# The SSM bias of prior inputs is added by GpSimd instead of by matmuls, and the head of the kernel is reordered

## The chip, the cores and the metric

The kernel runs as one program on 8 cores of one Trainium2 chip. Every core computes 128 rows of the output on its own, from its own window of the input; the cores exchange nothing. The time is the device time of the slowest core in microseconds (us). The profile is one execution, and its page shows the slowest core, core 7.

## The reference, cut to what matters

The reference is one transformer-like layer over 1024 tokens of width 1024. The change touches its first stage only, the input projection and the state-space (S5) branch:

```python
z = x @ w_in + b_in                      # su = 512 columns of z, ff = 8 columns
fq, fk, fv, ff, su, cq, ck, cv, g_fox, g_ssm, g_ca = jnp.split(z, ...)
cum = cumsum(log_sigmoid(ff))            # forgetting attention
xr = einsum('bsgc,gpc->bsgp', ug, bbr)   # S5: ug is su in groups of 16 channels
_, _, hr, hi = associative_scan(..., (a_r, a_i, xr, xi))
y = einsum(hr, c_re) - einsum(hi, c_im) + d * su
```

Attention, gates, cross-attention and the gated feed-forward part follow and are not touched. All results are float32.

## The kernel before, in words

Each core holds a window of `NX` = 1026 tokens in SBUF with the model dimension on the partitions, in `KD` = 8 tiles of 128 rows. 896 of the tokens (`PRIOR`, 7 blocks of 128) come before the core's own 130. A float32 product is made of three products in a faster format: x and w are each split into a high part (`XH`, `WH`: written by ScalarE) and a low part (`XL`, `WL`: written by VectorE as the difference), and TensorE accumulates xh*wh, xh*wl and xl*wh.

`BLOCKS` lists the work of the first stage in order: blocks 0 to 6 are the prior inputs `UTOK` of the S5 branch, first half of the channels; 7 to 10 are the same for the own tokens (`UOWN`); 11 to 17 are the prior inputs, second half; 18 to 25 are the keys of forgetting attention (two weight slots of four blocks each), and so on. `pe_first` computes blocks 0 to 6 side by side, tile by tile, while the 8 tiles of x and of the first weight slot arrive by DMA from SyncE's queue. Per tile it runs three groups of 7 products. It starts with 12 products on a constant tile (`ONES`), for nothing but activity. After the eighth tile `pe_su_bias` adds the bias: two products per block with the row of bias (`SUBH`, `SUBL`) and the row of valid flags (`VROWR`) on one partition, as the last of the block's accumulation. `pe_block` does the same at the end of each of the blocks 11 to 17. Between them are the forget logits (L566, 64 records in a trace) and the own blocks.

ScalarE empties each block from PSUM into `UTOK` (`act_block`) and splits the next weight slots. VectorE follows a list written out by hand: low parts of the tiles, in between small steps of the S5 rates on 128x16 tiles (`rates_in`, `angles`, `half_angles`, `first_step`, `doubled`), low parts of the second slot (`split_lo`), then the forget logits from PSUM (`FFB`, L1763), five further doublings, the discretised B and C matrices, the cumulative sum of the forget logits, the low parts of slot 2 (needed by block 18), the table of phases `VT` (`phases`, L1804 to L1816), the low parts of slot 3 (needed by block 22), the table `TT` (`table_rows`) and the low parts of slot 4. TensorE transposes `TT` after block 22 and 23, and `pe_prior` then multiplies the tables with `UTOK`.

GpSimd clears constants, issues 11 small loads once x tile 5 has arrived, then the load of the valid keys (`VK8`) and, once the cumulative sums are ready (`cum_ready`), their store; next on its queue is the scan of the own tokens, which begins at about 165 us. ScalarE's own queue issues the loads of the forget weights (`WFF`), the rates (`SP`), the flags (`VROW`) and the bias row (`SUB`) at the very start, and ScalarE waits for the rates behind x tile 0.

Of the kernel before, what the change touches and what calls it, by code (L numbers as in the profile page):

```python
# [26 lines left out]
P = 128  # L27
# [224 lines left out]
def hybrid_layer(nc, xT, x_own, memT, w_slots, w_ff, b_ff, b_cols, su_bias, valid_u, valid_k, fox_halo_mask,  # L252
                 ca_mask, ca_halo_mask, halo_on, g_row, b_row, back_count, lam_re, lam_im, log_dt, b_re, b_im, c_re, c_im,
                 ssm_d, rel, rel_halo, conv, ln_cols, cum_scratch, out):
    with ExitStack() as ctx:
# [41 lines left out]
        VROW, SUB = at("VROW", 203.25, PRIOR), at("SUB", 191.25, HALF)  # L297
        VROWR, SUBH, SUBL = at("VROWR", 161, PRIOR, F32R), at("SUBH", 193.25, HALF, F32R), at("SUBL", 164.5, HALF, F32R)
# [80 lines left out]
        sub_hi, sub_lo = sem("su_bias_hi"), sem("su_bias_lo")  # L379
# [4 lines left out]
        rates, bias_clear = sem("rates_loaded"), sem("bias_rows_cleared")  # L384
# [153 lines left out]
        def pe_su_bias(pe, j):  # L538

            _, _, a, b = BLOCKS[j]  # L540
            for part in (SUBH, SUBL):
                mm = pe.matmul(bank(block_bank(j))[:, 0:256], VROWR[:, P * b:P * b + P],
                               part[:, 256 * a:256 * a + 256], start=False, stop=(part is SUBL))
            mm.then_inc(blk_done, 1)

        def pe_first(pe):

            pe.wait_ge(wff_clear, 1)
            for _ in range(12):
                pe.matmul(bank(7)[:, 0:P], ONES[:, :], ONES[:, :], start=True, stop=True)  # L550
            for k in range(KD):
                for x_, w_, done in ((xh, wh, x_hi), (xh, wl, w0_lo), (xl, wh, x_lo)):
                    pe.wait_ge(done, k + 1)
                    for b in range(OUTER):
                        pe.matmul(bank(block_bank(b))[:, 0:256], x_[:, k, P * b:P * b + P], w0_slice(w_, k),  # L555
                                  start=(k == 0 and x_ is xh and w_ is wh), stop=False)
# [26 lines left out]
        def pe_block(pe, j):  # L583
# [6 lines left out]
            for k in range(KD):  # L590
                q, kk = 2 * s + k // 4, k % 4
                if kind in ("u", "fv", "cv"):
                    p0 = {"u": P * b, "fv": K0 + P * b, "cv": CA0 + (64 + P * (b - 1) if b else 0)}[kind]
                    w = slice(kk * 256, kk * 256 + 256)
                    for x_, w_ in ((xh, wh), (xh, wl), (xl, wh)):
                        mm = pe.matmul(dst[:, 0:256], x_[:, k, p0:p0 + P], w_(q)[:, w],  # L596
                                       start=(k == 0 and x_ is xh and w_ is wh),
                                       stop=(k == KD - 1 and x_ is xl and kind != "u"))
# [7 lines left out]
            if kind == "u":  # L606
                pe_su_bias(pe, j)
            else:
                mm.then_inc(blk_done, 1)
# [18 lines left out]
        def pe_prior(pe, t):  # L628
# [4 lines left out]
            pe.wait_ge(blk_free, SU_BLOCKS)  # L633
# [619 lines left out]
        def _(pool):  # L1253
            pool.memset(ONES[:, :], 1.0 / D)
            pool.memset(WF[:, :], 0.0).then_inc(wff_clear, 1)
            for rows_ in (VROWR, SUBH, SUBL):
                pool.memset(rows_[:, :].bitcast(F32), 0.0).then_inc(bias_clear, 1)
# [874 lines left out]
```

## Time and profile before

| what | value |
|---|---|
| median of the runs (3) | 611.44 us, lowest 611.07, highest 667.85 |
| the profiled execution | 610.51 us, span of the slowest core 608.7 us |
| spans of cores 0 to 7 | 606.6, 607.0, 606.7, 606.7, 605.0, 607.2, 607.8, 608.7 us |
| TensorE busy | 588.6 us, 97% of the span |
| VectorE busy | 338.0 us, 56% |
| ScalarE busy | 203.7 us, 33% |
| GpSimd busy | 92.9 us, 15% |
| chain that ended last | 87% on TensorE |

The span counts from a core's first instruction to its last; the device time is 1.8 us longer. TensorE's share is an average over stages: the places where it stands still are few, and most of them lie in the first 10 us and in the attention part.

### The profile page before, as it was taken

How to read it: one execution, taken by the hardware profiler on the slowest of the kernel's cores; microseconds unless marked ns; L12 is line 12 of the kernel's file. 1: busy time of each engine (PE TensorE's matmuls, PEld its weight loads, DVE VectorE, ACT ScalarE, POOL GpSimd, SP SyncE). 2: the span in 40 equal slices, each digit the busy share in tenths (PEclk: the TensorE clock that was granted, in tenths of full speed). 3: DMA queues.
4: the chain of work that ended last, by engine and by line, in shares of the span. 5: the costliest groups of instructions: out<-in, count | busy, mean ns of one | idle time of the engine just before them, and what ended most of it. 6: DMA issues, size and time to landing. Idle time of an engine off the chain costs nothing.

```text
span 608.7 us, 11818 instructions; the slowest of 8 cores (605.0 to 608.7 us)
## 1 busy us (share of the span) xinstructions
PE 588.6 (97%) x4907; PEld 554.2 (91%) x4907; DVE 338.0 (56%) x916; ACT 203.7 (33%) x410; POOL 92.9 (15%) x160
## 2 busy tenths in 40 slices
PE   6999999999999999999999999999999989999994
PEld 6989887899999999987888989999899979999994
DVE  2879992465767664123641636442612277546894
ACT  4638214212122211233552634330523232113670
POOL 3300000000044466302312620000101010000000
PEclk7999999999999999999999999999999998999999
DMA  7812212010210324599996865999584996999201
GB/s 221 243 51 93 72 26 114 0 70 3 67 40 34 105 74 144 166 303 310 305 341 220 285 209 165 312 342 338 174 289 144 301 331 238 285 293 307 82 1 36
DMA packets 19610, 108.56 MB, mean 178 GB/s; under 512 B 3346, under 2 KB 4914, under 8 KB 8420
## 3 DMA queue, kind: packets, MB, share of 16 engines
q1 hardware_dynamic: 15408, 97.01, 48.1%
q0 software_dynamic: 3568, 10.73, 6.6%
q8 instruction: 39, 0.64, 0.4%
q14 instruction: 15, 0.12, 0.1%
q10 hardware_dynamic: 580, 0.06, 0.1%
HBM read 107.23 MB, written 0.56 MB: 177 GB/s over the span
## 4 chain that ended last, share of the span: by engine, by line
PE 87%; issue 5%; DVE 3%; ACT 2%; DMA 1%; POOLq 0%; POOL 0%; DVEq 0%; SPq 0%
PE PS L518 29%; PE PS L596 17%; PE PS L604 13%; PE PS L1621 7%; PE PS L1140 5%; PE PS L555 4%; PE PS L791 2%; PE PS L805 2%; PE PS L638 1%; PE PS L853 1%; PE PS L579 1%; DMA RAW<-in_w_slots 1%; PE PS L675 1%; PE PS L688 1%; PE PS L857 1%
## 5 line engine op out<-in xcount | busy, mean ns | idle before, releaser
L518 PE MATMUL PS<-XF,RAW 128*128 128x130 f32 (+1 forms) x704 | 80.8, 278 | 2.6 <-DVE HP L2019 2.6
L518 PEld LDWEIGHTS PS<-XF,RAW 128*128 128x128 f32 x704 | 80.5, 194 | 3.0 <-DVE HP L2019 2.8
L596 PE MATMUL PS<-WH,XH 128*128 128x256 f32 x280 | 80.3, 287 | 0.0
L596 PE MATMUL PS<-WL,XH 128*128 128x256 f32 x280 | 78.6, 281 | 0.0
L596 PE MATMUL PS<-WH,XL 128*128 128x256 f32 x280 | 78.5, 281 | 0.0
L518 PE MATMUL PS<-XRES,RAW 128*128 128x130 f32 x512 | 60.0, 276 | 0.0
L518 PEld LDWEIGHTS PS<-XRES,RAW 128*128 128x128 f32 x512 | 58.3, 190 | 1.2 <-issue 1.0
L596 PEld LDWEIGHTS PS<-WH,XH 128*128 128x128 f32 x280 | 52.8, 188 | 2.3 <-ACT VC L617 0.4
L596 PEld LDWEIGHTS PS<-WL,XH 128*128 128x128 f32 x280 | 52.7, 188 | 0.0
L596 PEld LDWEIGHTS PS<-WH,XL 128*128 128x128 f32 x280 | 52.7, 188 | 0.0
L604 PE MATMUL PS<-XH,WH 128*128 128x512 f32 (+1 forms) x128 | 46.6, 364 | 0.0
L604 PE MATMUL PS<-XH,WL 128*128 128x512 f32 (+1 forms) x128 | 46.0, 360 | 0.0
L604 PE MATMUL PS<-XL,WH 128*128 128x512 f32 (+1 forms) x128 | 46.0, 359 | 0.0
L899 DVE CUSTOM_DVE_ANT_0 SB<-PS,MB 128x1024 f32<-128x1024 f32 (+1 forms) x16 | 16.4, 1025 | 32.5 <-PE PS L791 17.2
L497 DVE TENSOR_TENSOR WKL<-RAW,WKH 128x1024 fp32r<-128x1024 f32 x16 | 18.9, 1221 | 17.5 <-ACT WKH L490 17.4
L604 PEld LDWEIGHTS PS<-XH,WH 128*128 128x128 f32 x128 | 24.1, 188 | 3.3
L604 PEld LDWEIGHTS PS<-XH,WL 128*128 128x128 f32 x128 | 24.1, 188 | 2.8
L604 PEld LDWEIGHTS PS<-XL,WH 128*128 128x128 f32 x128 | 24.1, 188 | 2.7
L739 POOL TENSOR_TENSOR YG<-T 128x130 f32<-128x130 f32 x16 | 7.7, 479 | 122.7 <-DVE T L704 122.6
L1178 DVE TENSOR_TENSOR WDL<-RAW,WDH 128x1024 fp32r<-128x1024 f32 (+1 forms) x24 | 25.8, 1128 | 0.0
L1140 PE MATMUL PS<-WDH,HPH 128*128 128x256 f32 x88 | 25.0, 284 | 0.0
L1518 ACT ACTIVATE GL<-CV 128x128 f32<-128x128 f32 x22 | 6.8, 310 | 54.1 <-DVE CV L2012 54.1
(386 smaller groups left out, 1270.5 us busy)
## 6 DMA issues: line engine op xcount, KB each, us to landing
RAW<-in_w_slots SPq DMA_DIRECT2D x87, 1024.0 KB, 7.8
XRAW<-in_xT SPq DMA_DIRECT2D x8, 513.0 KB, 8.6
MB<-cum_scratch POOLq DMA_DIRECT2D x8, 512.0 KB, 16.2
MB<-in_rel POOLq DMA_DIRECT2D x8, 320.0 KB, 8.4
RAW<-in_w_slots SPq DMA_DIRECT2D x8, 128.0 KB, 9.9
MRAW<-in_memT POOLq DMA_DIRECT2D x1, 1024.0 KB, 19.0
XRES<-in_x_own POOLq DMA_DIRECT2D x1, 520.0 KB, 6.7
GROW<-in_g_row POOLq DMA_DIRECT2D x1, 512.0 KB, 10.2
```

The lines of the kernel that those rows point to most:

```text
L497: dve.tensor_tensor(WKL[HOME[n]][:, c], RAWS[HOME[n]][:, c], WKH[i % 2][:, c].bitcast(F32), ALU.subtract).then_inc(mem_lo, 1)
L518: mm = pe.matmul(dst[:, f, t], w[:, c0:c0 + P], x[:, k, t], start=(k == 0), stop=(k == nk - 1))
L555: pe.matmul(bank(block_bank(b))[:, 0:256], x_[:, k, P * b:P * b + P], w0_slice(w_, k), start=(k == 0 and x_ is xh and w_ is wh), stop=False)
L596: mm = pe.matmul(dst[:, 0:256], x_[:, k, p0:p0 + P], w_(q)[:, w], start=(k == 0 and x_ is xh and w_ is wh), stop=(k == KD - 1 and x_ is xl ...
L604: mm = pe.matmul(dst[:, 0:n], w_(q)[:, w], x_[:, k, p0:p0 + n], start=(k == 0 and i == 0), stop=(k == KD - 1 and i == 2))
L739: pool.tensor_tensor(YG[:, g:g + OWN], t4(0), t4(1), ALU.add).then_inc(yadd, 1)
L791: mm = pe.matmul(PS[:, c0:c0 + w], q[r, p, HALO:OWN], keys[r, p, k0 + c:k0 + c + w], start=True, stop=(kind != "fox" or not last))
L805: mm = pe.transpose(turn_bank(u, g)[:, i * P:(i + 1) * P], src[:, col:col + P], IDN[:, :])
L899: dve.tensor_tensor_reduce(prob_tile(u)[:, 0:n], PS[:, c0:c0 + n], bias, 1.0, LOWEST, ALU.add, ALU.max, MX[:, b:b + 1]).then_inc(s_sum, 1)
L1140: mm = pe.matmul(dst, hp_tile(x, k), w, start=(k == 0 and i == 0), stop=(k == FF_TILES - 1 and i == 2))
L1178: dve.tensor_tensor(WDL[HOME[q // 2]][:, c0:c0 + w], raw_piece(q)[:, 0:w], WDH[d % WD_RING][:, 0:w].bitcast(F32), ALU.subtract).then_inc(w ...
L1621: mm = pe.matmul(dst[:, f, :], a, b, start=(k == 0 and t == 0), stop=(k == KD - 1 and t == 2))
```

## The change

Four edits. (1) The bias of the prior inputs is no longer part of TensorE's accumulation: the 28 products of `pe_su_bias` go, with the clearing and splitting of their rows. GpSimd loads the bias row into all partitions (`SUBB`) and the flags as a column per block (`VCOL`), and for each of the 14 blocks multiplies 256 bias columns by the flag (`SUBM`) and adds them to `UTOK` after ScalarE has written it: `bias_inputs(0)` behind the 11 small loads, `bias_inputs(1)` behind the store of the cumulative sums. `pe_prior` waits for all 14. (2) The products on the constant tile are 22 instead of 12. (3) The load of the forget weights is issued behind x tile 1, and their copy is made behind tile 7. (4) The first step of the rates is taken behind tile 1 instead of tile 0, the second behind tile 2, and `doubled(1)` behind the last tile instead of behind tile 6.

```diff
-        def pe_su_bias(pe, j):
-            _, _, a, b = BLOCKS[j]
-            for part in (SUBH, SUBL):
-                mm = pe.matmul(bank(block_bank(j))[:, 0:256], VROWR[:, P * b:P * b + P],
-                               part[:, 256 * a:256 * a + 256], start=False, stop=(part is SUBL))
-            mm.then_inc(blk_done, 1)
...
-            for _ in range(12):
+            for _ in range(22):
                 pe.matmul(bank(7)[:, 0:P], ONES[:, :], ONES[:, :], start=True, stop=True)
...
-            pe.wait_ge(sub_hi, 2)
-            pe.wait_ge(sub_lo, 1)
-            for j in range(OUTER):
-                pe_su_bias(pe, j)
...
-            pe.wait_ge(blk_free, SU_BLOCKS)
+            pe.wait_ge(u_biased, 2 * NPB)
...
+            pool.dma_start(SUBB[:, :], su_bias.partition_broadcast(P)).then_inc(sub_loaded, 16)
+            with nc.allow_non_contiguous_dma("a column of flags per block of tokens"):
+                pool.dma_start(VCOL[:, :], valid_u.rearrange("o (n p) -> p (o n)", p=P)).then_inc(sub_loaded, 16)
+            def bias_inputs(a):
+                for j, (_, kind, half, b) in enumerate(BLOCKS):
+                    if kind == "u" and half == a:
+                        c = slice(256 * a, 256 * a + 256)
+                        n = NPB * a + b
+                        tmp = SUBM[:, n % 2 * 256:n % 2 * 256 + 256]
+                        if n >= 2:
+                            pool.wait_ge(u_biased, n - 1)
+                        pool.tensor_scalar(tmp, SUBB[:, c], VCOL[:, b:b + 1], None,
+                                           ALU.mult).then_inc(masked_bias, 1)
+                        pool.wait_ge(masked_bias, n + 1)
+                        pool.wait_ge(blk_free, j + 1)
+                        pool.tensor_tensor(utok[:, b, c], tmp, utok[:, b, c], ALU.add).then_inc(u_biased, 1)
+            pool.wait_ge(sub_loaded, 32)
+            bias_inputs(0)
             pool.wait_ge(blk_done, U1)
             pool.dma_start(VK8[0:8, :], valid_k).then_inc(vk_loaded, 16)
             pool.wait_ge(cum_ready, 1)
             pool.dma_start(cum_scratch, FFE[0:8, :]).then_inc(cum_out, 16)
+            bias_inputs(1)
...
-            act.dma_start(WFF[:, :], w_ff).then_inc(wff_loaded, 16)
...
-            act.wait_ge(wff_loaded, 16)
-            act.wait_ge(wff_clear, 1)
-            act.activation(wf[:, :, 0:8], v3(WFF, KD, 8), ACT.Copy).then_inc(wff_ready, 1)
...
-                if k == 0:
+                if k == 1:
                     act.wait_ge(rates, 48)
                     act.activation(spv(4), spv(2), ACT.Exp).then_inc(sa, 1)
+                    act.dma_start(WFF[:, :], w_ff).then_inc(wff_loaded, 16)
...
-            dve.wait_ge(sub_hi, 1)
-            dve.wait_ge(bias_clear, 3)
-            TT(SUBL[32:33, :], SUB[32:33, :], SUBH[32:33, :].bitcast(F32), ALU.subtract).then_inc(sub_lo, 1)
```

On GpSimd, between the small loads and the scan, the queue before holds (`VK` is the tile of valid keys, `YG` the first tile of the scan):

```order
30 L1278 DMA LNC<-in_ln_cols 128x32
31 L1280 DMA VK_93<-in_valid_k 8x1024 [waits block_done]
32 L1282 DMA cum_scratch<-FFE 8x1024 [waits cum_ready]
33 L739 TENSOR_TENSOR YG<-T_101 128x130 [waits scan_turned]
34 L740 TENSOR_TENSOR YG<-T_101 128x130
```

and of the change, the rows that repeat left out (rows 32 to 43 and 48 to 59 are six more such pairs each):

```order
27 L1263 DMA LNC<-in_ln_cols 128x32
28 L1264 DMA SUBB<-in_su_bias 128x512
29 L1266 DMA VCOL<-in_valid_u 128x7x1
30 L1277 TENSOR_SCALAR SUBM<-SUBB,VCOL 128x256 [waits su_bias_loaded]
31 L1281 TENSOR_TENSOR UTOK<-SUBM,UTOK 128x256 [waits block_copied,su_bias_masked]
...
44 L1286 DMA VK_93<-in_valid_k 8x1024 [waits block_done]
45 L1288 DMA cum_scratch<-FFE 8x1024 [waits cum_ready]
46 L1277 TENSOR_SCALAR SUBM<-SUBB,VCOL 128x256 [waits prior_inputs_biased]
47 L1281 TENSOR_TENSOR UTOK<-SUBM,UTOK 128x256 [waits block_copied,su_bias_masked]
...
60 L726 TENSOR_TENSOR YG<-T_99 128x130 [waits scan_turned]
```

Fourteen instructions now stand ahead of the load of the valid keys, and fourteen between the store of the cumulative sums and the scan.

On ScalarE, at the head, the queue before holds (`WF` holds the placed forget weights, `SP` the rates):

```order
1 L1365 DMA WFF<-in_w_ff 128x64
2 L1367 DMA SP<-in_lam_re 128x16
...
5 L1368 DMA VROW<-in_valid_u 1x896
6 L1369 DMA SUB<-in_su_bias 1x512
7 L1372 ACT_TABLE_LOAD [waits ff_weights_cleared]
8 L1372 ACTIVATE WF<-WFF 128x8x8 [waits ff_weights_loaded]
9 L1375 ACTIVATE WH<-RAW_106 128x256 [waits x_loaded0]
10 L1376 ACTIVATE XH<-XRAW 128x1026
11 L1379 ACTIVATE SP<-SP 128x16 [waits rates_loaded]
12 L1375 ACTIVATE WH<-RAW_106 128x256 [waits x_loaded1]
```

and of the change:

```order
4 L1376 ACT_TABLE_LOAD
5 L1376 ACTIVATE WH<-RAW_104 128x256 [waits x_loaded0]
6 L1377 ACTIVATE XH<-XRAW 128x1026
7 L1376 ACTIVATE WH<-RAW_104 128x256 [waits x_loaded1]
8 L1377 ACTIVATE XH<-XRAW 128x1026
9 L1380 ACTIVATE SP<-SP 128x16 [waits rates_loaded]
10 L1381 DMA WFF<-in_w_ff 128x64
11 L1376 ACTIVATE WH<-RAW_104 128x256 [waits x_loaded2]
```

The wait for the rates has moved one tile back, and the load of the forget weights stands behind it.

## Rows read from the trace of the kernel before

**Rows 1.** The page, part 1: busy us, share of the span, instructions.
```profile
PE 588.6 (97%) x4907; PEld 554.2 (91%) x4907; DVE 338.0 (56%) x916; ACT 203.7 (33%) x410; POOL 92.9 (15%) x160
```

**Rows 2.** Timeline of core 7, 0 to 32 us: start, us, engine, line, op.
```profile
1.25 4.78 PE L550 MATMUL PS<-ONES 128*128 128x128 f32 x24 [1.25 <-POOL WF L1255]
...
9.58 1.86 PE L555 MATMUL PS<-WH,XH 128*128 128x256 f32 x7 [3.55 <-ACT XH L1376]
...
17.19 0.99 PE L555 MATMUL PS<-WH,XH 128*128 128x256 f32 x7
...
18.02 0.99 PE L555 MATMUL PS<-WL,XH 128*128 128x256 f32 x7
...
24.95 1.05 ACT L1376 ACTIVATE XH<-XRAW 128x1026 fp32r<-128x1026 f32 x1
...
30.46 0.68 DVE L1756 TENSOR_TENSOR SUBL<-SUB,SUBH 1x512 fp32r<-1x512 f32 x1
```

**Rows 3.** Core 7 by windows: length, busy us per engine, PEclk, DMA share, GB/s.
```profile
8.50:9.00 0.50, 0.00 (x0) 0.00 (x0) 0.39 (x1) 0.50 (x2) 0.00 (x0) 0.55 0.87 302
...
15.00:15.50 0.50, 0.50 (x5) 0.50 (x4) 0.50 (x1) 0.50 (x2) 0.00 (x0) 0.62 1.30 217
```

**Rows 4.** Core 3: its first product on x in the timeline, and a window.
```profile
8.56 1.30 PE L555 MATMUL PS<-WH,XH 128*128 128x256 f32 x7 [2.20 <-ACT XH L1376]
...
12.50:13.00 0.50, 0.50 (x5) 0.50 (x5) 0.50 (x1) 0.50 (x2) 0.00 (x0) 0.84 1.00 369
```

**Rows 5.** The chain that ended last, core 7, 0 to 60 us: start, us, what.
```profile
32.31 1.67 PE PS L542 x14
33.98 3.59 PE PS L566 x64
...
47.77 0.24 PE PS L542 x2
```

**Rows 6.** Timeline of core 7, 36 to 106 us, VectorE and TensorE.
```profile
37.70 2.00 DVE L1763 TENSOR_SCALAR FFB<-PS,DC 8x256 f32<-8x256 f32 x4 [2.62 <-issue]
...
62.46 2.34 DVE L443 TENSOR_TENSOR WL<-RAW,WH 128x1024 fp32r<-128x1024 f32 x2
...
67.16 0.48 PE L604 MATMUL PS<-XH,WH 128*128 128x512 f32 x1
...
85.62 2.36 DVE L443 TENSOR_TENSOR WL<-RAW,WH 128x1024 fp32r<-128x1024 f32 x2
...
89.57 0.40 PE L604 MATMUL PS<-XH,WH 128*128 128x512 f32 x1
...
90.10 2.28 DVE L1823 TENSOR_TENSOR TT<-MAGS,VT 128x2048 f32<-128x2048 f32 x1
...
95.17 1.04 PE L1557 MATMUL PS<-IDN,TT 128*128 128x128 f32 x8
...
105.28 0.99 PE L638 MATMUL PS<-UTOK,TJ 128*64 128x112 f32 x16 [0.84 <-ACT TJ L1416]
```

**Rows 7.** Timeline of core 7, VectorE and GpSimd, 168 to 345 us.
```profile
168.55 0.41 POOL L747 TENSOR_TENSOR HH<-P 128x130 f32<-128x130 f32 x1 [0.85 <-DVE P L724]
...
176.17 2.57 DVE L443 TENSOR_TENSOR WL<-RAW,WH 128x1024 fp32r<-128x1024 f32 x2
...
176.33 1.33 POOL L747 TENSOR_TENSOR HHX<-P 128x130 f32<-128x130 f32 x1 [1.30 <-DVE P L724]
...
320.14 1.54 POOL L1327 TENSOR_TENSOR MB<-MB,CAM 128x640 f32<-128x640 f32 x1 [5.98 <-DMA MB<-in_rel]
...
337.51 4.03 POOL L1327 TENSOR_TENSOR MB<-MB,CAM 128x640 f32<-128x640 f32 x2 [0.98 <-DVE SB L917]
...
338.91 3.72 DVE L478 TENSOR_TENSOR ML<-MRAW,MH 128x1024 fp32r<-128x1024 f32 x2 [1.48 <-ACT MH L472]
```

**Rows 8.** Timeline of core 7, GpSimd, 20 to 106 us.
```profile
27.24 0.54 POOL L1278 DMA_DIRECT2D LNC<-in_ln_cols  x1
...
62.82 0.54 POOL L1282 DMA_DIRECT2D cum_scratch<-FFE  x1 [17.07 <-DVE FFE L1833]
```

More of the change, by code:

```diff
@@ L383, in hybrid_layer @@
         w0_hi, w0_lo, w_hi, w_lo = sem("w_first_hi"), sem("w_first_lo"), sem("w_hi"), sem("w_lo")
-        rates, bias_clear = sem("rates_loaded"), sem("bias_rows_cleared")
+        rates = sem("rates_loaded")
         pair_done, pr_act, pr_dve = sem("pair_done"), sem("pair_emptied_by_act"), sem("pair_emptied_by_dve")
@@ L554, in pe_first @@
                     for b in range(OUTER):
-                        pe.matmul(bank(block_bank(b))[:, 0:256], x_[:, k, P * b:P * b + P], w0_slice(w_, k),
-                                  start=(k == 0 and x_ is xh and w_ is wh), stop=False)
-            pe.wait_ge(sub_hi, 2)
-            pe.wait_ge(sub_lo, 1)
-            for j in range(OUTER):
-                pe_su_bias(pe, j)
+                        last = k == KD - 1 and x_ is xl
+                        mm = pe.matmul(bank(block_bank(b))[:, 0:256], x_[:, k, P * b:P * b + P], w0_slice(w_, k),
+                                       start=(k == 0 and x_ is xh and w_ is wh), stop=last)
+                        if last:
+                            mm.then_inc(blk_done, 1)
             pe.wait_ge(wff_ready, 1)
@@ L597, in pe_block @@
                                        start=(k == 0 and x_ is xh and w_ is wh),
-                                       stop=(k == KD - 1 and x_ is xl and kind != "u"))
+                                       stop=(k == KD - 1 and x_ is xl))
                 else:
@@ L605, in pe_block @@
                                        start=(k == 0 and i == 0), stop=(k == KD - 1 and i == 2))
[L606 to L609, printed above, removed]
+            mm.then_inc(blk_done, 1)
         def act_block(act, j):
@@ L1255, in _ @@
             pool.memset(WF[:, :], 0.0).then_inc(wff_clear, 1)
-            for rows_ in (VROWR, SUBH, SUBL):
-                pool.memset(rows_[:, :].bitcast(F32), 0.0).then_inc(bias_clear, 1)
             pool.memset(IDN[:, :], 0.0)
@@ L1387, in _ @@
                     act.activation(spv(12), spv(10), ACT.Sin).then_inc(sa, 1)
-            act.wait_ge(sub_loaded, 32)
-            act.wait_ge(bias_clear, 3)
-            act.activation(SUBH[32:33, :], SUB[32:33, :], ACT.Copy).then_inc(sub_hi, 1)
-            act.activation(VROWR[32:33, :], VROW[32:33, :], ACT.Copy).then_inc(sub_hi, 1)
+            act.wait_ge(wff_loaded, 16)
+            act.wait_ge(wff_clear, 1)
+            act.activation(wf[:, :, 0:8], v3(WFF, KD, 8), ACT.Copy).then_inc(wff_ready, 1)
             for q in range(2, RING):
@@ L1743, in _ @@
                    ALU.subtract).then_inc(x_lo, 1)
-                if k == 0:
+                if k == 1:
                     rates_in()
@@ L1751, in _ @@
                     first_step()
[L1752 to L1756 removed]
+            doubled(1)
             for q in range(2, RING):
```

11 lines of the change are left out of this document (3 added, 8 removed).

## Prediction

> **What bounds the kernel.** I read the page first: TensorE is busy 97% of the span [rows 1], so whatever leaves its queue in the first stage counts in full, unless another engine then sets the pace. So I read the head of the slowest core in the timeline, then the chain of waits up to 60 us, then the timeline of VectorE against TensorE up to 106 us, to see how late VectorE's results are when TensorE asks for them. Last I looked in later stages for what happens when GpSimd and VectorE compute at the same time, because the change makes them do that where the kernel before does not.
>
> In the head TensorE runs the constant products from 1.25 to 6.03 us, stands still for 3.55 us, and starts on x at 9.58 [rows 2]. During the pause the granted clock falls from 2.4 to 1.2 GHz (0.55 in the window at 8.5) and it is back only in the window at 15.0, which shows 0.62 [rows 3]. After that a group of 7 products takes 0.83 us, from 17.19 to 18.02 [rows 2]. The tiles of x end their part at 32.31, the 14 bias products take 1.67, the forget logits 3.59 [rows 5].
>
> VectorE is the second thing to see. It waits 2.62 us for the forget logits, starts on them at 37.70, and from there works almost without a pause. It delivers the low parts of slot 2 at 64.80, and TensorE begins block 18 at 67.16; the low parts of slot 3 at 87.98, and block 22 begins at 89.57; the table at 92.38, and its transposes begin at 95.17 [rows 6]. TensorE never waits there, but the slack is only 2.4, 1.6 and 2.8 us. What takes more than that from VectorE lands on TensorE.
>
> **The change, part by part.** The sum is made for the profiled execution, 610.5 us (span 608.7 and 1.8 around it); the median of the runs, 611.4, lies 0.9 above it.
>
> *The head.* 24 records in 4.78 us are 12 products of 0.40 us [rows 2]; 22 of them end at 1.25 + 8.8 = 10.0, 0.4 later than x is ready. No pause, so I take it that the clock stays high. TensorE alone would finish the 24 groups at 10.0 + 24 x 0.83 = 29.9. But tile 6 is copied only at 24.95 + 1.05 = 26.0 [rows 2], because its data come late, and six groups follow: 26.0 + 5.0 = 31.0. I see no reason for the data to come earlier. So the stage ends at 31.0 instead of 32.3: **minus 1.3**, of the 2.8 that the clock alone would give (half of the stretch from 9.6 to about 15.2 [rows 3]). The rates are waited for one tile later; that frees ScalarE for tile 1, but tile 6 decides, so I cost it at nothing. If it were not covered, it could only help.
>
> *The bias products.* Fourteen behind x: **minus 1.67**. Two in each of seven blocks, 0.24 a block [rows 5]: **minus 1.7**, on TensorE alone. VectorE loses the split of the bias row, 0.68 [rows 2], and its ready time before the logits moves from 35.1 to 34.4; the logits then end at 31.0 + 3.6 = 34.6. So VectorE's long list starts 3.0 earlier, TensorE reaches block 22 4.7 earlier, at 84.9, and VectorE has its low parts at 87.98 - 3.0 = 85.0. With nothing else the two meet there, and the kernel would gain **4.6**. The slack of 1.6 is used up exactly.
>
> *The loads.* Two more loads on GpSimd's queue, behind the one issued at 27.24 [rows 8]: one has 896 single numbers. I take the bias to be there at 34 to 37 us. Nobody on TensorE waits for it; the fourteen instructions of the second half start behind the store of the cumulative sums, at 62.8 before and about 60 now, and must be done before the first product with the tables, at 105.28 before [rows 6, 8]. Some 12 us of work in 40: no wait there. The valid keys are loaded behind the first fourteen, at about 48; VectorE needs them only just ahead of that store.
>
> *GpSimd's 28 instructions against VectorE.* This is where I choose. Before, GpSimd's timeline shows only loads and stores between 6 and 165 us. Where both compute later, they exclude each other. The split L478 of two instructions takes 3.72 us beside the adds of L1327, where the same work alone takes 2.36 [rows 6, 7]: VectorE lost 1.36 to one add, whose length alone is 1.54 [rows 7]. The adds lost too, 4.03 for two. With the short add of 130 columns (0.41 alone) the split L443 takes 2.57 [rows 7]: 0.21 lost, and the add itself stretched to 1.33. Between 0.41 at 130 columns and 1.54 at 640 lies 0.69 at 256, and the loss lies 0.2 below the length, 0.5. VectorE's list in question is mostly instructions of 0.2 us chained by semaphores, which leave gaps; I take 0.45 for an add. For the flag multiply no row exists. It reads one tensor instead of two; its loss lies between 0 and the add's 0.5, and I take 0.15, since at 0.4 us of length it would resemble the short add (0.21). Sum: 14 x 0.45 + 14 x 0.15 = **8.4 us**, half of it ahead of block 18, half ahead of block 22. The bounds are 0 and 28 x 0.5 = 14.
>
> The Trainium skill, "SBUF — State Buffer", section "Who interferes with whom", says that a VectorE instruction with two SBUF inputs and a GpSimd instruction that reads SBUF hold a shared pair exclusively, for the whole instruction. By that rule an add would cost its full 0.69, and the fourteen alone 9.7; rows 7 show 0.2 less per add, and I go by the rows.
>
> *TensorE then.* Block 18: VectorE's low parts come at 64.8 - 3.0 + 4.2 = 66.0, TensorE is there at 67.2 - 4.7 = 62.5 and waits 3.5 us. Block 22: they come at 85.0 + 8.4 = 93.4; TensorE arrives at 66.0 + 22.4 (four blocks, 67.16 to 89.57) + about 2 for a clock that fell = 90.4 and waits 3. It restarts at 93.4 where it did at 89.57: **plus 3.8**. All behind hangs on TensorE and moves along. After a pause the clock costs something: on core 3 a pause of 2.20 us was enough for half clock until the window at 12.5 [rows 4], some 1.7 lost; on core 7 it was 2.8. The loss before block 22 hides in the wait; the one behind counts. I take **plus 1.6**.
>
> Sum: 610.5 + 3.8 + 1.6 = 615.9; 616.
>
> **Rivals.** *The two engines do not get in each other's way here.* VectorE's instructions are short, and much of their 0.2 us may not need SBUF at all. For it: in rows 7 the loss is always below the add's length. Against it: no row shows an add beside a two-input instruction at no loss. Then TensorE and VectorE meet at 85.0, and the time is 610.5 - 4.6 = 605.9. The point of decision is a total loss of 4.6 us: below it the kernel is faster.
>
> *VectorE loses far more.* The flag multiplies cost as much as the adds: 14 us. Block 22 starts at 99.0, plus 9.4, and the clock costs the full 2.8: 622.7. Were each of the 28 to cost a whole 0.69, it were 19.3 and 628. From 15 us of loss (block 22 at 100.0, plus 10.4, and 2.8 for the clock) the kernel is slower by over 2%. For it: VectorE's list has no pause that could absorb anything. Against it: a multiply of one tensor should be shorter than an add.
>
> *The head gains nothing*, because the tiles come no earlier, or because the 22 products end later than reckoned and hold up x on cores whose data are early. Then VectorE's list moves by 1.7 only, and everything ends 1.3 later: 617.2 with the forecast's other terms, 607.2 with the first rival's. That moves neither sign.
>
> **How the numbers follow.** Forecast (loss of 5 to 11 us, 610 to 620): 0.58. No collision, or less than 5 us (605.5 to 610): 0.27. Far more (over 620): 0.15. The time of the likeliest is 616. For 8 in 10 the range must take in most of the first rival and half of the second: 605.8 to 622; the forecast's own is 610 to 620. Two per cent is about what a measurement of this kernel can tell from no change: 12.2 us, so faster means under 599.2 and slower over 623.7. No case reaches 599.2: the full gain of clock and products is 2.8 + 3.4 us. Slower takes the upper part of the second rival, 0.09. Faster 0.01, the same 0.90.
>
> **What would show it.** The granted clock stays at 1.0 from 1 to 16 us, the last group on x ends near 31, no products with the bias. GpSimd busy with 28 instructions, at about 35 to 47 and 61 to 75 us, adds near 0.7 us or longer where they wait. The page's row for VectorE longer by about 8 us of busy time with the same instructions, chains of 0.2 us stretched in these windows. TensorE idle ahead of blocks 18 and 22, released by VectorE's low parts, with a dip in the clock behind each. I am wrong if VectorE's 8 doublings take as long as before while GpSimd adds, if TensorE has no pause at block 22, or if tile 6 or 7 of x arrives at another time than before by over a microsecond.

## Result and profile after

| | before | after |
|---|---|---|
| median of the runs, us | 611.32 (4, one of them 667.85) | 617.62 (4; 616.01 to 618.18) |
| profiled execution, us | 610.51 | 617.37 |
| span of the slowest core, us | 608.7 (core 7) | 615.6 (core 3) |

The ratio of the comparable runs is **1.011, 95% interval 1.009 to 1.013**: some 6.5 us slower, inside 2%. In some executions the cores of one die run at a lower clock for a long stretch; all times and ratios below leave these out, and what is read below from the profiles of experiments 7 and 8 lies ahead of that stretch, which begins in them at 75 us or later.

The page of after, parts 1, 2 and 4 (core 3), against [rows 1]:

```profile
PE 590.0 (96%) x4899; PEld 553.3 (90%) x4899; DVE 344.8 (56%) x915; ACT 202.4 (33%) x408; POOL 118.9 (19%) x187
...
PEclk9999897999999999999999999999999998999998
...
PE 76%; DVE 12%; issue 5%; DMA 2%; ACT 2%; SPq 1%; POOLq 0%; POOL 0%; DVEq 0%
```

TensorE lost 28 products with the bias and won ten constant ones, and is still 1.4 us longer busy: part of its work ran at half clock (the 8 and the 7 in the fifth and seventh slice). VectorE has one instruction less and 6.8 us more of busy time. GpSimd has 26 us more. The chain that ended last was 87% TensorE's before; now VectorE carries 12% of it.

TensorE's waits from 40 to 130 us, cores 3 and 7 (what waited, for what: us in total, times, longest):

```profile
PE PS L594 <- DVE WL L442: 6.8, 2, 3.5
...
PE PS L625 <- ACT TJ L1417: 0.8, 1, 0.8
...
PE PS L594 <- DVE WL L442: 5.1, 2, 3.1
```

The first line is new. It is there on all eight cores, 5.1 to 8.2 us in two waits; the kernel before has only the second. The two places in the timeline of core 3 (`L442` is the split to low parts, L443 before; `L594` the first product of blocks 18 and 22, L604 before), against [rows 6]:

```profile
35.71 2.01 DVE L1760 TENSOR_SCALAR FFB<-PS,DC 8x256 f32<-8x256 f32 x4
...
63.98 2.34 DVE L442 TENSOR_TENSOR WL<-RAW,WH 128x1024 fp32r<-128x1024 f32 x2
66.43 0.76 PE L594 MATMUL PS<-XH,WH 128*128 128x512 f32 x1 [3.21 <-DVE WL L442]
...
91.38 2.36 DVE L442 TENSOR_TENSOR WL<-RAW,WH 128x1024 fp32r<-128x1024 f32 x2
93.84 0.77 PE L594 MATMUL PS<-XH,WH 128*128 128x512 f32 x1 [3.55 <-DVE WL L442]
```

From the forget logits to the low parts of slot 3 VectorE's list takes 91.38 - 35.71 = 55.67 us; before it took 85.62 - 37.70 = 47.92 [rows 6]. I call this stretch *the list*; it is the number that most of the experiments are read by. Before, it is 47.83 to 47.93 on all eight cores; after, 54.86 to 56.18, mean 55.6.

What stretches it, 42 to 45 us of core 3, VectorE and GpSimd alone:

```profile
41.93 0.18 DVE L1732 TENSOR_TENSOR SP<-PRM 128x16 f32<-128x16 f32 x1
...
42.31 0.74 POOL L1281 TENSOR_TENSOR UTOK<-SUBM,UTOK 128x256 f32<-128x256 f32 x1
42.34 0.75 DVE L1735 SCALAR_TENSOR_TENSOR PRM<-PRM 128x16 f32<-128x16 f32 x1
43.02 0.92 POOL L1277 TENSOR_SCALAR SUBM<-SUBB,VCOL 128x256 f32<-128x256 f32 x1
43.13 0.41 DVE L1714 TENSOR_TENSOR SP<-PRM 128x16 f32<-128x16 f32 x1
43.46 0.17 DVE L1715 TENSOR_TENSOR SP<-PRM 128x16 f32<-128x16 f32 x1
...
44.03 0.74 POOL L1281 TENSOR_TENSOR UTOK<-SUBM,UTOK 128x256 f32<-128x256 f32 x1
44.09 0.73 DVE L1718 TENSOR_TENSOR PRM<-PRM,SP 128x16 f32<-128x16 f32 x1
```

A VectorE instruction of 0.18 us that starts just after an add ends with the add: 0.75 or 0.73, 0.55 lost. One that starts beside a flag multiply (L1277) takes 0.41, 0.23 lost; the others beside the same multiply take their 0.17 or 0.18. So the multiply is the longer instruction (0.92 against 0.74) and here the cheaper one.

The clock, in windows of core 3, the last line of core 0 (length; PE, PEld, DVE, ACT, POOL busy; granted clock; DMA share; GB/s):

```profile
5.00:10.00 5.00, 3.44 (x30) 3.25 (x30) 0.99 (x2) 1.36 (x2) 0.00 (x0) 1.00 0.86 247
10.00:15.00 5.00, 4.87 (x41) 4.67 (x40) 3.63 (x8) 3.05 (x7) 0.00 (x0) 1.00 1.01 317
...
65.00:70.00 5.00, 3.57 (x10) 2.89 (x11) 4.44 (x16) 0.62 (x2) 4.83 (x5) 0.66 0.33 88
...
95.00:100.00 5.00, 5.00 (x14) 3.87 (x13) 5.00 (x4) 0.00 (x0) 0.00 (x0) 0.51 0.57 210
...
10.00:15.00 5.00, 4.98 (x29) 4.99 (x30) 4.47 (x8) 3.15 (x8) 0.00 (x0) 0.66 0.97 345
```

In the head of core 3 the clock is full throughout, where before it fell to half on this core too [rows 4]. That is not so on every core. TensorE pauses ahead of x for 1.96 us on core 0, 1.74 on core 4 and 1.88 on core 7, and on each of them the clock is at half for part of the window from 10 to 15 us, which shows 0.66; core 5 has such a dip from 23 us on. On core 3 the pause is 1.56 us and costs no clock. Before, the window from 5 to 20 us shows 0.77 on core 7, 0.89 on four cores and 1.00 on three.

It falls as well behind the two new waits. Behind that at block 18 it falls on seven cores (core 5 had waited only 2.24 us), but on core 4, which waited 3.38 us, it does not. Behind the second, core 3 makes 14 products in 5 us. Seven cores wait 3.24 to 4.80 us ahead of block 22 and all of them show a dip behind it: from the start of block 22 to the transposes they take 7.0 to 8.4 us, where the kernel before took 5.6 [rows 6]. Core 7, held up longer behind block 18, comes later to block 22, waits 2.00 us there, keeps its clock and takes 5.64; its span is 611.7.

### The profile page after: what moved, and what is told of

Read it like the earlier page. It is cut to its first block, busy times and chain, and to the rows that moved or that the text cites. A ratio compares the mean times of both kernels' runs of the same rounds, so it can differ in the third digit from the quotient of the medians.

```text
span 615.6 us, 11835 instructions; the slowest of 8 cores (611.6 to 615.6 us)
## 1 busy us (share of the span) xinstructions
PE 590.0 (96%) x4899; PEld 553.3 (90%) x4899; DVE 344.8 (56%) x915; ACT 202.4 (33%) x408; POOL 118.9 (19%) x187
## 4 chain that ended last, share of the span: by engine, by line
PE 76%; DVE 12%; issue 5%; DMA 2%; ACT 2%; SPq 1%; POOLq 0%; POOL 0%; DVEq 0%
PE PS L517 29%; PE PS L586 13%; PE PS L594 9%; PE PS L1622 7%; PE PS L1127 5%; DMA RAW<-in_w_slots 2%; PE PS L778 2%; PE PS L792 2%; PE PS L547 1%; PE PS L625 1%; PE PS L840 1%; PE PS L662 1%; DVE DBL L1811 1%; PE PS L675 1%; PE PS L844 1%
## 5 line engine op out<-in xcount | busy, mean ns | idle before, releaser
L594 PE MATMUL PS<-XH,WH 128*128 128x512 f32 (+1 forms) x128 | 48.5, 379 | 6.8 <-DVE WL L442 6.8
L594 PE MATMUL PS<-XL,WH 128*128 128x512 f32 (+1 forms) x128 | 47.6, 372 | 0.0
L594 PE MATMUL PS<-XH,WL 128*128 128x512 f32 (+1 forms) x128 | 47.4, 370 | 0.0
L594 PEld LDWEIGHTS PS<-XH,WH 128*128 128x128 f32 x128 | 25.1, 196 | 11.0 <-DVE WL L442 7.4
L594 PEld LDWEIGHTS PS<-XH,WL 128*128 128x128 f32 x128 | 25.1, 196 | 3.2
L594 PEld LDWEIGHTS PS<-XL,WH 128*128 128x128 f32 x128 | 25.2, 197 | 3.0
L1127 PE MATMUL PS<-WDL,HPH 128*128 128x256 f32 x88 | 24.9, 283 | 0.0
```

What stands on the lines that cost most here:

```text
L594: mm = pe.matmul(dst[:, 0:n], w_(q)[:, w], x_[:, k, p0:p0 + n], start=(k == 0 and i == 0), stop=(k == KD - 1 and i == 2))
L1127: mm = pe.matmul(dst, hp_tile(x, k), w, start=(k == 0 and i == 0), stop=(k == FF_TILES - 1 and i == 2))
```

## Experiments

The time beside each is the median and the ratio to the kernel before on the same chip; the 95% interval stands in brackets. Of the code the lines that matter are shown, and `...` stands for lines left out. Line numbers shift by a few between kernels.

**1. No bias at all.** The masks and adds are left out (the output lacks the bias), the loads and the edits of the head stay. The products with the tables wait for ScalarE's copies instead, as in the kernel before.

```diff
-            pe.wait_ge(u_biased, 2 * NPB)
+            pe.wait_ge(blk_free, SU_BLOCKS)
...
-                        pool.tensor_scalar(tmp, SUBB[:, c], VCOL[:, b:b + 1], None,
-                                           ALU.mult).then_inc(masked_bias, 1)
-                        pool.wait_ge(masked_bias, n + 1)
-                        pool.wait_ge(blk_free, j + 1)
-                        pool.tensor_tensor(utok[:, b, c], tmp, utok[:, b, c], ALU.add).then_inc(u_biased, 1)
```

> The changed kernel without GpSimd's 14 flag multiplies and 14 adds (the bias of the prior inputs is left out of the output; its two loads stay). Theory A, GpSimd's 28 instructions take VectorE's time: VectorE's list between the forget logits and the low parts of slot 3 takes 47.9 us again as in the kernel before (it took 55.7 on core 3 with the change), TensorE waits for nothing ahead of blocks 18 and 22, the clock keeps 1.0 there, and the time is 607 to 609. Theory B, the waits come from somewhere else (tiles of x that arrive later, VectorE's list that starts late, the loads on GpSimd's queue): the waits of 3.5 and 3.3 us stay and the time is above 614.

607.24 us (607.6 with all its runs), 0.9933 [0.992, 0.995]. The list is 47.8 to 47.9 again and TensorE has no wait at blocks 18 and 22 that the profile lists. So GpSimd's 28 instructions cost some 11 us (1.011 - 0.993 of 611; each ratio has its own runs of the kernel before), and everything else that the change does gains 4.1 [3.2, 5.0]. One thing differs from the kernel before: there block 22 starts 1.6 us behind the end of VectorE's low parts, here 0.10 us behind it, on all eight cores. TensorE and VectorE meet there, as the prediction had reckoned, so a further saving on TensorE alone ahead of block 22 should gain nothing (argued, not tried).

**2. Masks only.** The adds are left out, so nothing reaches `UTOK`.

```diff
-                        pool.wait_ge(blk_free, j + 1)
-                        pool.tensor_tensor(utok[:, b, c], tmp, utok[:, b, c], ALU.add).then_inc(u_biased, 1)
```

> The changed kernel without the 14 adds (the bias is left out of the output), the 14 flag multiplies stay. In the trace of the change a multiply is 0.92 to 0.98 us long, but VectorE loses only about 0.2 at its start. If that reading holds, 14 x 0.2 = 2.8 us are taken from VectorE, TensorE's slack of 1.6 to 1.7 is passed by little, and the time is 608 to 611. If a multiply excludes VectorE for its whole length as an add does, 14 x 0.8 = 11 us are taken and the time is 619 or more.

609.19 us, 0.9963 [0.995, 0.998]. List 49.3 to 50.0, mean 49.7: plus 1.8 for 14 masks, **0.13 each**, where 0.2 was expected. TensorE waits 1.4 to 1.9 us for low parts.

**3. Adds only.** The bias is added without its flags.

```diff
-                        pool.tensor_scalar(tmp, SUBB[:, c], VCOL[:, b:b + 1], None,
-                                           ALU.mult).then_inc(masked_bias, 1)
-                        pool.wait_ge(masked_bias, n + 1)
...
-                        pool.tensor_tensor(utok[:, b, c], tmp, utok[:, b, c], ALU.add).then_inc(u_biased, 1)
+                        pool.tensor_tensor(utok[:, b, c], SUBB[:, c], utok[:, b, c], ALU.add).then_inc(u_biased, 1)
```

> The changed kernel without the 14 flag multiplies: the adds take the unmasked bias, so tokens before the start of the sequence get a bias too. If an add takes 0.55 us from VectorE (the stretched instructions of the change's trace), 14 x 0.55 = 7.7 us less what falls beside instructions that read PSUM: time 612 to 616, TensorE waits ahead of blocks 18 and 22. If the multiplies were the cost, it falls to 607 to 610.

615.92 us, 1.0064 [1.005, 1.008]. The time is as expected, but the list is not: 50.9 to 51.9, mean 51.4, so plus 3.5 instead of up to 7.7. That is also less than the whole change (7.7) minus the masks (1.8), and the two halves say why. Without the masks, the first seven adds run back to back, ahead of and beside the logits' instructions, and cost 0.4 within the list; the second seven fall on the short chains and cost 3.1, **0.44 each**. But the list does not hold all that the first seven cost. They also hold up its start: it begins 4.3 to 6.7 us behind the end of the stage on x, mean 5.2, where it is 3.7 without any bias work. That 1.4, the 3.5 of the list and 1.4 to 2.6 us of clock behind block 22 make up 6.3 to 7.5 of the 8 us between this kernel and experiment 1. Core 3, second half:

```profile
63.45 3.52 POOL L1276 TENSOR_TENSOR UTOK<-SUBB,UTOK 128x256 f32<-128x256 f32 x5
63.58 0.65 DVE L1806 TENSOR_TENSOR DBL<-VT,PRM 128x16 f32<-128x16 f32 x1
64.16 0.77 DVE L1807 TENSOR_TENSOR DBL<-VT,PRM 128x16 f32<-128x16 f32 x1
64.97 0.67 DVE L1808 TENSOR_TENSOR VT<-DBL 128x16 f32<-128x16 f32 x1
65.67 0.66 DVE L1803 TENSOR_TENSOR DBL<-VT,PRM 128x32 f32<-128x32 f32 x1
66.25 0.77 DVE L1804 TENSOR_TENSOR DBL<-VT,PRM 128x32 f32<-128x32 f32 x1
67.06 0.20 DVE L1805 TENSOR_TENSOR VT<-DBL 128x32 f32<-128x32 f32 x1
```

Five of VectorE's instructions of 0.19 become 0.65 to 0.77, and the sixth, behind the adds, is short again. In the second half of the whole change the loss is 4.3 (27.39 against 23.10, means over the cores), and masks alone lose 1.1 there: 3.1 + 1.1 = 4.2. In that half the two prices nearly add up. In the first half of the list they do not (3.4 against 0.4 + 0.8). With the masks between them the adds fall later, on the doublings inside the list, and the start is held up by 0.35 only instead of 1.4; counted from the end of the stage on x it is 3.8 against 1.8 + 0.8.

**4. Memsets in place of the adds.** No masks; each add becomes a memset of 768 columns, as long as an add, which writes SBUF and reads nothing (no bias in the output).

```diff
...
-                        pool.tensor_tensor(utok[:, b, c], tmp, utok[:, b, c], ALU.add).then_inc(u_biased, 1)
+                        pool.memset(SUBM[:, :], 0.0).then_inc(u_biased, 1)
```

> The changed kernel with the 14 masks left out and each of the 14 adds replaced by a memset of 768 columns, about as long as an add (0.7 us) but reading nothing from SBUF; so the bias is left out. Theory that GpSimd's reading of SBUF is what VectorE waits for: VectorE's list from the forget logits to slot 3 keeps its undisturbed 47.9 us and the time is that without any bias, 607 to 608.5. Rival (any GpSimd instruction that touches SBUF does it, or its semaphores do): the list takes 51 us or more, as with the adds alone, and the time is 612 to 616.

607.85 us, 0.9939 [0.992, 0.996], the time of no bias at all. Fourteen memsets of 0.74 us each; the list is 47.8 to 47.9 on seven cores, 48.3 on core 0. Core 3, second half, and one row of core 0, first half:

```profile
62.40 3.93 POOL L1277 MEMSET SUBM<- 128x768 f32 x5
63.20 0.19 DVE L1807 TENSOR_TENSOR DBL<-VT,PRM 128x16 f32<-128x16 f32 x1
...
63.74 0.19 DVE L1804 TENSOR_TENSOR DBL<-VT,PRM 128x32 f32<-128x32 f32 x1
...
37.17 0.66 DVE L1713 TENSOR_SCALAR SP<-SP 128x16 f32<-128x16 f32 x1
```

The same VectorE instructions as in experiment 3, beside GpSimd instructions of the same length with a semaphore each: 0.19 each. So what these two-input instructions wait for is not that GpSimd is busy, writes SBUF or moves semaphores; of what the add does beyond that, reading SBUF is what is left. Two things limit this. The one-input instruction L1713 does wait for a memset: on six cores one of them takes 0.28 to 0.66 where it takes 0.17 alone, and on core 0, where it falls inside the list, it accounts for the excess of 0.4. And the flag multiply reads SBUF as well, yet in the change a two-input instruction that starts 0.11 behind it takes 0.41 and the next one, still beside it, 0.17. So reading alone does not set the price, and why the multiply is cheap no run here shows. The Trainium skill ("SBUF — State Buffer", "Who interferes with whom") names reading GpSimd instructions as the ones that exclude a VectorE instruction with two inputs; by that rule the memset should cost them nothing and the two-input add much, and the trace agrees. For the multiply the same rule would give a full exclusion, and the 0.17 above goes against it.

**5. The same 28 instructions, later.** They wait for the table `TT`; the prior stage waits for seven adds up to its eighth step, then for 14.

```diff
-            pe.wait_ge(u_biased, 2 * NPB)
+            pe.wait_ge(u_biased, NPB if t < ST // 2 else 2 * NPB)
...
-            bias_inputs(0)
...
+            pool.wait_ge(tt_ready, 1)
+            bias_inputs(0)
             bias_inputs(1)
```

> The same work as the change, but GpSimd begins its 28 instructions only when VectorE has the table TT ready (about 90 us), and a product with the tables waits for the half of the channels that it reads (7 adds for the first eight, 14 for the others). Theory A: VectorE's list is undisturbed, 47.9 us; the first half is ready at about 90 + 12 = 102, the product with the tables comes at about 102 as well, so at most 1 to 2 us of wait: 607 to 610. Theory B: 614 or more, since the same instructions and loads are there. If GpSimd's work on its own were too long, TensorE would wait 5 us or more ahead of the first product with the tables.

612.03 us, 1.0005 [0.999, 1.002]: equal to the kernel before, and between the two theories. The list is 47.8 to 47.9 and the waits at blocks 18 and 22 are gone, but the first product with the tables waits. Core 6:

```profile
92.17 2.89 POOL L1277 TENSOR_SCALAR SUBM<-SUBB,VCOL 128x256 f32<-128x256 f32 x1 [29.02 <-DVE TT L1821]
95.15 0.73 POOL L1281 TENSOR_TENSOR UTOK<-SUBM,UTOK 128x256 f32<-128x256 f32 x1
...
105.47 0.72 POOL L1281 TENSOR_TENSOR UTOK<-SUBM,UTOK 128x256 f32<-128x256 f32 x1
...
106.34 1.76 PE L625 MATMUL PS<-UTOK,TJ 128*64 128x112 f32 x16 [3.70 <-POOL UTOK L1281]
```

The first mask takes 2.89 us, most of it beside VectorE's long split, and the seventh add ends at 106.2 where TensorE is ready at 102.6. The product then takes 1.76 where it took 0.99 [rows 6]. All eight cores wait there, 3.65 to 3.74 us (0.84 before), and on all of them the clock falls to half during this wait or behind it. The expectation had the seven adds ready 1 to 2 us late at most; it left out the stretched mask. Of the 11 us, some 6.5 came back by moving the work; this wait and its clock dip make up the rest.

**6 to 9. The head.** Experiment 6 is the constant products alone, on the kernel before (12 to 22, one line).

> The kernel before with 22 constant products instead of 12, nothing else. Theory: the constant products alone hold the clock, so this gives all that the head gives, and as much as the three head edits together, minus 1 to 1.5 us against the kernel before. Rival: the moved load of the forget weights and the moved rates matter; then this differs from the run with edits 2 to 4 by more than 1 us, in either direction.

Ratio 1.0002 [0.9986, 1.0018]: nothing, where 1 to 1.5 us were expected. The clock does stay full through the head, on all eight cores. Experiment 7: edits 2 to 4, with the bias left on TensorE as before.

> The kernel before with edits 2 to 4 alone: 22 constant products, forget weights and rates taken later; the 28 products with the bias stay on TensorE and GpSimd adds nothing. Theory (the forecast's head term): the clock keeps its full speed, the stage on x ends about 1.3 us earlier, VectorE's list starts 1.3 us earlier or a little more, 609.5 to 611. Rival (the head gains nothing, because the data of the later tiles come as late or later): 611.5 to 612.5, ratio 0.999 to 1.001.

Only one comparable run is left, of 611.26 us, between the theory and the rival; by itself it decides nothing. Experiment 8: the change with the load of the forget weights issued first again.

```diff
+            act.dma_start(WFF[:, :], w_ff).then_inc(wff_loaded, 16)
...
-                    act.dma_start(WFF[:, :], w_ff).then_inc(wff_loaded, 16)
```

> The changed kernel with the load of the forget weights issued first again, as in the kernel before (their copy stays behind tile 7). Theory that the moved load crowds the x tiles: x tiles 4 to 7 arrive 1 to 2 us earlier than in the changed kernel, VectorE starts on the forget logits about 1 to 2 us earlier, 615.5 to 616.5. Rival (arrival varies from run to run and has nothing to do with this load): 617 to 618, as the changed kernel, start of the logits at 35.4 on the mean over cores.

1.0075 [1.005, 1.010], against 1.011 [1.009, 1.013] of the whole change, which has its own runs of the kernel before; its three runs are 615.3 to 615.8. Experiment 9: no bias (left out as in experiment 1), with `first_step`, VectorE's small instructions behind tile 5, moved behind tile 7. Edit 4 does not touch these.

```diff
-                elif k == 5:
-                    first_step()
+            first_step()
             doubled(1)
```

> The kernel without any bias work (not added at all), with VectorE's first step of the rates moved from behind x tile 5 to behind tile 7. Theory (what holds the head is VectorE's low part of tile 6, 1.6 us late because of that step, and not the clock or the transfers): the low part of tile 6 comes about 1.5 us earlier, the stage on x ends 0.5 to 1 us earlier on the mean over cores, 606.6 to 607.4. Rival (transfers hold it): the stage ends as before, 607.5 to 608.5, or later where VectorE's list then starts later.

607.06 us, 0.9932 [0.992, 0.995], against 607.24 and 0.9933 without the move: no gain that shows. The end of the stage on x in the profiled executions, mean over the eight cores (lowest to highest):

| kernel | stage on x ends | VectorE starts the list |
|---|---|---|
| before | 31.0 (30.2 to 32.3) | 36.4 |
| before, 22 constant products | 30.8 (30.0 to 32.0) | 36.2 |
| edits 2 to 4 alone | 29.9 (28.7 to 32.4) | 35.8 |
| after | 31.3 (29.9 to 32.4) | 35.4 |
| after, forget weights first | 30.3 (29.0 to 32.1) | 34.3 |
| no bias | 31.2 (29.5 to 32.9) | 34.9 |
| no bias, first step late | 30.8 (29.7 to 32.4) | 34.8 |

Cores of one execution lie up to 3.7 us apart, so a mean of eight is known to about 0.4. The half clock of before (0.89 on four cores and 0.77 on one over 15 us) is worth 1.3 us on the mean over the eight, by estimate; with 22 constant products alone it is gone on all cores, and the stage ends 0.2 earlier. One reason stands in the timeline of core 7, of after:

```profile
23.81 1.05 ACT L1377 ACTIVATE XH<-XRAW 128x1026 fp32r<-128x1026 f32 x1
...
24.78 0.17 DVE L1724 TENSOR_TENSOR SP<-SP 128x16 f32<-128x16 f32 x1
...
26.90 1.22 DVE L1743 TENSOR_TENSOR XL<-XRAW,XH 128x1026 fp32r<-128x1026 f32 x1
27.15 0.98 PE L547 MATMUL PS<-WL,XH 128*128 128x256 f32 x7
28.18 1.09 PE L547 MATMUL PS<-WH,XL 128*128 128x256 f32 x7
```

TensorE's last group on tile 6 starts at 28.18, 0.06 behind the low part of that tile (26.90 + 1.22 = 28.12); four groups later, at 31.7, the stage ends. ScalarE's copy of the tile had ended at 24.86. On seven of the eight cores of after the stage ends 4.8 to 5.0 us behind the start of that low part, on one 6.0; before, 5.5 to 7.2, so there it was not what TensorE waited for. VectorE makes it late because it takes the first step of the rates (from 24.78 on) first. With the step moved (experiment 9) the low part starts at 24.5 on the mean over cores instead of 26.3, and the distance is 6.1 to 6.7; but then, on core 0:

```profile
19.57 0.42 ACT L1370 ACTIVATE WH<-RAW 128x256 fp32r<-128x256 f32 x1 [2.87 <-DMA RAW<-in_w_slots]
...
20.99 1.10 PE L547 MATMUL PS<-WH,XH 128*128 128x256 f32 x7 [0.83 <-ACT XH L1371]
```

ScalarE waits 2.87 us for the data of tile 4, and TensorE 0.83 for its copy. Twelve groups of 0.83 follow, which makes 31.0, and the stage ends at 31.6. So on this core the arrival of the data stands behind VectorE as the next bound.

**10. One product a block.** Edits 2 to 4, and the bias stays on TensorE: its high part on partition 32, its low part on 64, the flags on both, so that one product adds both parts.

```diff
-            for part in (SUBH, SUBL):
-                mm = pe.matmul(bank(block_bank(j))[:, 0:256], VROWR[:, P * b:P * b + P],
-                               part[:, 256 * a:256 * a + 256], start=False, stop=(part is SUBL))
-            mm.then_inc(blk_done, 1)
+            pe.matmul(bank(block_bank(j))[:, 0:256], VROWR[:, P * b:P * b + P],
+                      SUBH[:, 256 * a:256 * a + 256], start=False, stop=True).then_inc(blk_done, 1)
```

> Edits 2 to 4, and the bias stays on TensorE in one product a block instead of two: the high part of the bias on one partition and the low part on another, with the flags on both. GpSimd adds nothing. If the price of the changed kernel is GpSimd beside VectorE, this keeps half of the gain of the removed products and pays nothing for it: 1.7 us above the kernel with no bias at all (607.6), so 609 to 610, with no wait of TensorE ahead of blocks 18 and 22. Rival (one of ScalarE's four small copies of rows, or the low part, comes later than tile 7's products end): TensorE waits up to 1 us there, 610 to 611.

609.06 us, 0.9970 [0.996, 0.999]. No waits at blocks 18 and 22, list 47.8 to 47.9. That is as expected: half of what the removed products gain, at no price.

**11. Hybrid.** The first half of the channels as in experiment 10 (7 products), the second half by GpSimd behind the table, as in experiment 5. The semaphore of the low part, `sub_lo`, counts the seven adds too.

```diff
-            pe.wait_ge(u_biased, 2 * NPB)
+            pe.wait_ge(blk_free, SU_BLOCKS)
+            if t >= ST // 2:
+                pe.wait_ge(sub_lo, NPB + 1)
```

> Edits 2 to 4; the bias of the first half of the channels stays on TensorE in one product a block (7 products, high and low part on two partitions), that of the second half is added by GpSimd, but only behind VectorE's table (92 us) and needed at the ninth step of the prior stage. Theory: the collisions then fall where VectorE has slack, so the price is 7 products, 0.85 us, above the kernel without a bias (607.6): 608 to 609.2, ratio 0.994 to 0.997, no wait of TensorE at blocks 18 and 22 nor for the adds. Rival (GpSimd's late work holds up VectorE's low parts of slot 4, or the ninth step waits for the adds): 610 to 613.

**608.22 us, 0.9954 [0.994, 0.997]**: the lowest ratio of the kernels that compute all of the reference, though its interval overlaps that of experiment 10; by the ratios 2.8 us below the kernel before and 9 to 10 below the change. The wait of experiment 5 is gone, though the first mask is stretched as it was there. GpSimd's fourteen run from 91.57 to 105.5 on core 0,

```profile
91.57 2.79 POOL L1292 TENSOR_SCALAR SUBM<-SUBB,VCOL 128x256 f32<-128x256 f32 x1 [29.13 <-DVE TT L1838]
...
104.80 0.74 POOL L1295 TENSOR_TENSOR UTOK<-SUBM,UTOK 128x256 f32<-128x256 f32 x1
```

and TensorE waits between 40 and 200 us only for what it waited for before, 0.8 us, and on core 1 another 0.2 for VectorE's low parts.

**12. Hybrid, with the first step behind tile 7.**

> The hybrid (first half of the bias in one product a block, second half by GpSimd late) with VectorE's first step of the rates behind tile 7. If both theories hold: 607.4 to 608.6, the fastest of the kernels that add the whole bias. If the step's move gains nothing: as the hybrid, 608 to 609.2. If the late adds cost something: 610 or more.

609.68 us, 0.9975 [0.996, 0.999]: 1.5 us above the hybrid. None of the three expectations named the cause. The low part of the bias row stands behind the moved step on VectorE (31.39 on core 0), and TensorE waits for it:

```profile
31.39 0.68 DVE L1770 TENSOR_TENSOR SUBH<-SUB,SUBL 1x512 fp32r<-1x512 f32 x1
32.22 1.83 PE L542 MATMUL PS<-SUBH,VROWR 128*128 128x256 f32 x7 [2.48 <-DVE SUBH L1770]
...
33.00:34.00 1.00, 1.00 (x8) 0.78 (x7) 1.00 (x2) 1.00 (x5) 0.00 (x0) 0.50 0.06 16
```

The stage on x had ended at 29.7; a wait of 2.48 us follows, with the clock at half behind it, and the list starts at 38.45 instead of 36.7. All eight cores wait there, 0.67 to 2.48 us.

## Why the prediction came out

Forecast 616.0, measured 617.6 (profiled 617.37), and the case that was given 0.58 is the one that happened. The mechanism was right, but the match is closer than the single terms deserve: the head term missed, and other errors made up for it.

- **The head term is the step that failed.** I let the stage on x end 1.3 us earlier and VectorE's list start 3.0 us earlier (34.7). On the mean over cores the stage ended no earlier (31.3 against 31.0) and the list started 1.0 earlier (35.4 against 36.4); from slowest to slowest core 2.0. I took ScalarE's copy of tile 6 as the last bound and left out VectorE's low part of the same tile, which ends 3.3 us behind it on core 7. Experiment 6, the constant products alone, shows that a full clock gains nothing measurable here. The clock itself came as forecast on four cores only; on the other four it fell to half for a part of the head. I had also taken core 7, which started the list latest of the eight before (37.7 against 36.4 on the mean) and had the lowest clock in the head (0.77 from 5 to 20 us), for the kernel. The rival that the head gains nothing describes it better. Of the 1.67 that the products behind x leave free, the list sees 1.0: the stage ended 0.3 later, and GpSimd's first instructions hold up the start by 0.35 on the mean. The rival's 617.2 lies next to the 617.37 of the profile, but that is partly luck: the collisions came 0.7 cheaper than taken and the clock 1.2 dearer.
- **The price of a constant product** was 0.40 by [rows 2] and is 0.30 to 0.37: 22 take 6.6 to 8.1 us, not 8.8. So "no pause" failed on four cores: TensorE stands still for 1.6 to 2.0 us before x on cores 0, 3, 4 and 7, and on three of them the clock falls.
- **The removed products**: of 3.4 expected, experiment 1 shows 4.1 for these and the head together, experiment 10 shows 1.8 for half of them and the head. That leaves 0 to 0.7 for the head, in line with the table.
- **The collisions**: 8.4 expected, 7.7 measured (7.0 to 8.3). The prices of one instruction were 0.45 and 0.15; where the work falls on the short chains they are 0.44 (experiment 3) and 0.15 (experiment 2, second half). The sum is lower because the first instructions run beside the logits; on cores 3, 4, 6 and 7 they hold up the start of the list instead. On core 4 it starts 5.2 us behind the end of the stage, on the undelayed cores 3.7. I had expected the mask shorter than the add; it is longer, 0.92, and the estimate was right for the wrong length. By the rule of the Trainium skill that I quoted (the whole instruction is exclusive), an add would have cost 0.69. The single rows come near to it, as the stretched instruction ends with the add: 0.55 lost of 0.74. The list shows 0.44 on the mean, as not every add is met at its start. For the multiply that rule does not hold here (experiment 4).
- **Blocks 18 and 22**: forecast waits of 3.5 and 3, core 3 shows 3.21 and 3.55. Low parts of slot 3 forecast at 93.4; 93.74 on core 3, 93.4 on the mean over cores. Here the late start (+0.7) and the cheaper collisions (-0.7) cancel, so the match is not worth what it seems.
- **The clock**: 1.6 taken. Seven cores lose 1.4 to 2.8 us behind block 22 (mean 1.8), core 7 nothing. The size was right for a core; but the time is that of the slowest of eight, and core 3 lost 2.8. This is most of the 1.6 us by which I was low: 93.84 - 89.57 = 4.3 and 2.8 make 7.1, against 6.9 between the two spans. That core 3 and not core 4 ends last has another cause: core 4 reaches the products with the tables later (112.87 against 112.33), but on core 3 the clock falls once more, behind a wait of 2.56 us that ends at 509.7 us; core 4 has the same wait and passes it at full clock. From these products to the end core 3 takes 503.3 us and core 4 502.0.
- **The rivals.** The case without collisions was put at a gain of 4.6; experiments 1 and 4, which make that case, gain 4.1 and 3.7.

**Open.** Whether the moved load of the forget weights delays the x tiles. With it first again the stage ended 1.0 earlier, the list started 1.1 earlier and the time was some 2 us lower, as the theory said. But the two ratios rest on different runs of the kernel before, and their intervals nearly touch; and the kernel with edits 2 to 4 alone has the late load and an early end too (29.9).

## What to carry to other kernels

Work moved to an idle engine is not free because that engine is idle: ask what it reads, and which chain runs beside it. Here an add of 0.74 us cost VectorE 0.44, so fourteen beside its chains would cost 6.2 (an estimate), where the 28 products that they replaced had cost TensorE 3.4; the seven late ones of the hybrid cost nothing that shows, since nobody waited for VectorE there. A list on the second engine that ends 1.6 us ahead of its consumer is a bound already, and a wait that it causes may be paid a second time in clock. And when a stage is fed by several engines in turn, take the last of them as its bound, on all cores and not on the slowest one.

## Of the hardware, not expected

- A GpSimd memset of 768 columns (0.74 us) beside VectorE's two-input instructions on 128x16 costs them nothing (0.19 stays 0.19); an add of the same length makes those that start just behind its start 0.6 to 0.77. A one-input TENSOR_SCALAR of 0.17 us is held up by both, to 0.28 to 0.66 by the memset (experiment 4).
- On GpSimd a multiply of 128x256 by one scalar per partition takes 0.92 us, longer than the two-input add of the same size (0.73), and costs VectorE a third of what the add does (0.13 to 0.15 against 0.44).
- A GpSimd mask that starts beside a VectorE split of 128x1024 stretches from 0.92 to 2.8 us, while the split keeps its length (2.35 for two, the row "91.99 2.35 DVE L442" of core 6 in experiment 5).
- Behind a wait of 2.00 us TensorE kept its full clock on core 7; behind waits of 3.24 to 4.80 us at the same place it fell to half on the seven others, for a loss that differs from 1.4 to 2.8 us (3.37 us of wait cost 1.4, 3.55 cost 2.8). The length of the wait alone does not decide it: ahead of block 18 core 5 waited 2.24 us and the clock fell, core 4 waited 3.38 and it did not.
